# Loading the wide condition and the first modulation blocks without waiting for the first modulation's weights

**Trace summary.** One profiled execution on the slowest core, in us unless ns is written; L12 is line 12 of the kernel. 1 busy time (PEld: TensorE's weight loads), 2 busy tenths in 40 slices (PEclk: granted clock), 3 DMA queues, 4 the chain that ended last, 5 costly groups with the idle time before them and its releaser, 6 DMA issues.

```text
span 2237.3 us, 33627 instructions
## 1 busy us (share of the span) xinstructions
PE 2136.5 (95%) x12626; PEld 1817.2 (81%) x12626; DVE 1342.5 (60%) x2244; ACT 868.5 (39%) x1366; POOL 220.5 (10%) x288
## 2 busy tenths in 40 slices
PE   6999999999999999999999999999999988898998
PEld 3888878987677878988888888888899777788998
DVE  3888775634554647588874366565265554675555
ACT  5332222533552434432222253332244552345553
POOL 0010122000011101210011100001110001001001
PEclk9999999999999999999999999999999999899999
DMA  7555554422120234355553334444333220154555
GB/s 288 188 189 196 194 166 136 133 85 90 43 80 35 71 118 151 123 199 200 192 184 103 115 127 147 142 150 125 98 128 131 93 77 31 59 178 150 187 175 154
DMA packets 95872, 303.86 MB, mean 136 GB/s; under 512 B 10656, under 2 KB 17312, under 8 KB 93856
## 3 DMA queue, kind: packets, MB, share of 16 engines
q1 hardware_dynamic: 76480, 232.96, 31.6%
q0 software_dynamic: 18720, 69.21, 9.0%
q10 hardware_dynamic: 576, 0.34, 0.0%
HBM read 291.99 MB, written 10.49 MB: 135 GB/s over the span
## 4 chain that ended last, share of the span: by engine, by line
PE 56%; DVE 5%; ACT 3%; issue 1%; DMA 1%; DVEq 0%; ACTq 0%; SPq 0%
PE ps L2038 17%; PE ps L2040 16%; PE ps L2039 16%; DVE w_lo L1466 1%; ACT w_hi L833 1%; PE ps L2404 1%; PE ps L2407 1%; PE ps L2415 1%; PE ps L2474 0%; PE ps L2476 0%; PE ps L2226 0%; PE ps L2428 0%; PE ps L2354 0%; PE ps L2285 0%; PE ps L2171 0%
## 5 line engine op out<-in xcount | busy, mean ns | idle before, releaser
L2038 PE MATMUL ps<-h_hi,w_hi 128*128 128x512 f32 (+1 forms) x2176 | 774.5, 356 | 30.5 <-DVE w_lo L1466 11.7
L1466 DVE TENSOR_TENSOR w_lo<-raw,w_hi 128x1024 fp32r<-128x1024 f32 (+2 forms) x416 | 475.7, 1147 | 470.8 <-ACT w_hi L833 466.5
L2040 PE MATMUL ps<-h_hi,w_lo 128*128 128x512 f32 (+1 forms) x2176 | 757.1, 348 | 0.0
L2039 PE MATMUL ps<-h_lo,w_hi 128*128 128x512 f32 (+1 forms) x2176 | 757.0, 348 | 0.0
L833 ACT ACTIVATE w_hi<-raw 128x1024 fp32r<-128x1024 f32 (+2 forms) x416 | 404.6, 974 | 624.3 <-DMA raw<-in_w_down 307.4
L2038 PEld LDWEIGHTS ps<-h_hi,w_hi 128*128 128x128 f32 x2176 | 414.9, 191 | 109.1 <-issue 27.5
L2040 PEld LDWEIGHTS ps<-h_hi,w_lo 128*128 128x128 f32 x2176 | 414.9, 191 | 51.5
L2039 PEld LDWEIGHTS ps<-h_lo,w_hi 128*128 128x128 f32 x2176 | 415.1, 191 | 49.1
L2038 PE MATMUL ps<-a_hi,w_hi 128*128 128x512 f32 (+1 forms) x1050 | 358.5, 341 | 10.4 <-DVE buf_b L1931 4.4
L2039 PE MATMUL ps<-a_lo,w_hi 128*128 128x512 f32 (+1 forms) x1050 | 356.1, 339 | 0.0
L2040 PE MATMUL ps<-a_hi,w_lo 128*128 128x512 f32 (+1 forms) x1050 | 356.0, 339 | 0.0
(11 more groups left out here) (258 smaller groups left out, 1685.3 us busy)
## 6 DMA issues: line engine op xcount, KB each, us to landing
raw<-in_w_up SPq DMA_DIRECT2D x176, 512.0 KB, 3.7
ada<-in_w_ada_t POOLq DMA_DIRECT2D x128, 512.0 KB, 3.9
raw<-in_w_down SPq DMA_DIRECT2D x64, 384.0 KB, 3.1
raw<-in_w_gate SPq DMA_DIRECT2D x48, 512.0 KB, 3.4
raw<-in_w_down SPq DMA_DIRECT2D x64, 320.0 KB, 2.9
raw<-in_w_proj SPq DMA_DIRECT2D x32, 512.0 KB, 3.2
raw<-in_w_merge SPq DMA_DIRECT2D x16, 512.0 KB, 3.7
raw<-in_w_out SPq DMA_DIRECT2D x16, 512.0 KB, 3.3
```

The lines of the kernel that those rows point to most:

```text
L1466: vec.tensor_tensor(w_lo[:, j % RING, 0:cols], raw[:, j, 0:cols], w_hi[:, j % RING, 0:cols].bitcast(F32), ALU.subtract).then_inc(s_lo, 1)
L2038: pe.matmul(out, wh, rows_hi[:, i, c], start=first, stop=False)
L2039: pe.matmul(out, wh, rows_lo[:, i, c], start=False, stop=False)
L2040: return pe.matmul(out, wl, rows_hi[:, i, c], start=False, stop=last)
```

**Old kernel.**

| what | before |
|---|---|
| median of three runs | 2249.1 us (2245.57 to 2251.47) |
| profiled execution, its own time | 2238.95 us |
| span of its profile | 2237.3 us |
| TensorE matmul busy | 2136.5 us (95%) |
| VectorE busy | 1342.5 us (60%) |
| ScalarE busy | 868.5 us (39%) |
| GpSimd busy | 220.5 us (10%) |
| DMA, mean over the span | 136 GB/s, 303.86 MB |

**Task.**

```python
s_lat = silu(c)                 # (1, 1024)
s_ctx = silu(c_ctx)[None]       # (1, 1024)
for l in range(2):
    mod   = s_lat @ w_ada[l] + b_ada[l]     # w_ada[l]: 1024 x 9216
    mod_c = s_ctx @ w_ada[l] + b_ada[l]
    ...
    # each sub-layer: h = rmsnorm(s, g) * (1 + scale) + shift; s = s + gate * f(h)
    x  = ffn_sublayer(x, mx[0:3], ...)
    xc = ffn_sublayer(xc, mc[0:3], ...)
    x, xc = mixer_sublayer(x, xc, mx[3:6], mc[3:6], ...)
    ...
return rmsnorm(x, norm_final)
```

**Patch.** GpSimd's queue no longer waits for the last part of `ada_first` before it issues the load of `c_wide` and those of the first two blocks of `ada`. The three transfers, their sizes, their queue and their order among themselves stay the same, and so do all later waits.

```diff
@@ -781,7 +781,6 @@
                                 .to_broadcast([P, 2, HD]), ALU.mult)
                         last.then_inc(kds.sem, 1)
 
-            pool.wait_ge(s_first[len(FIRST_PARTS) - 1], 16)
             load_c(0)
             load_ada(0, wait=False)
             with pool.Fori(1, KF) as r:
```

**Effect.** The kernel needs nearly the same time, 0.25% more.

The changed kernel takes 2251.36 us (median of 20 runs, 2245.86 to 2256.64) against 2244.94 us for the kernel before (median of 20 runs beside them, 2238.45 to 2251.47). The ratio is 1.0025 with a 95% interval of 1.0015 to 1.0035: slower by 5.6 us, between 3.4 and 7.9 us. (The two medians lie 6.4 us apart; the text goes by the ratio, which comes with an interval.)

The account below looks back on a forecast made before the run. The prediction took the first 35 us to be bound by DMA, with TensorE held by ada_first. It summed 2249.1 + 4.9 = 2254.0 us, range 2249.0 to 2258.0.

Parts of the forecast that it names:

- the one term of the sum: First 35 us: about 2.1 MB of c_wide and ada move ahead of ada_first's last part; 4.9 us at about 425 GB/s.
- Nobody waited for the early data: Behind the early loads: ScalarE reaches the SiLU of c_wide at 50.92 us in program order, so nothing is gained.
- The delay of x: At the start: x lands later, perhaps by 3 us, but that delay ends inside the same wait for ada_first.
- The shift persists: After 29.3 us: everything shifts by 4.9 us; TensorE, busy 95% of the span, has no slack to take it up.
- the four weight blocks of the feed-forward stage: The raw blocks: they come behind ada_first either way; the first two are cast once rows are copied, so give nothing back.
- The strongest other side: Moved bytes served only after the older queue: stays at 2249 us or falls to about 2247; chance of faster 0.04.

**Why the prediction was right.**

The prediction was 5 us slower, from 2.1 MB at 425 GB/s ahead of the transfer that TensorE waits for; measured were 5.6 us (ratio 1.0025, 1.0015 to 1.0035). The mechanism is shown, and the one term of the sum was a little small, 4.9 us where 5.43 us were measured.

- **Main cause.** The first 37 us are bound by full DMA engines, and the first matrix product of the feed-forward stage hangs on the 8 MB of first modulation weights. The change carried 2.1 MB of other data (the wide condition and two blocks of modulation weights, loaded from GpSimd's queue) ahead of their end, and they ended 5.43 us later (their last matmuls started at 34.75 us in place of 29.32). With half of those bytes early the wait for these weights ended 2.74 us later, with twice of them the last matmuls started 10.38 us later, and with three early loads of 16 KB in all, which took next to no engine time, 0.09 us later. In time, twice the bytes gave a ratio of 1.006 (1.0038 to 1.0083).
- **Nobody waited for the early data.** The prediction read from the rows that ScalarE comes to the wide condition only in the order of its own program, and that was so: its SiLU moved back from 50.92 to 56.37 us with the rest, though the data had landed by about 13 us. The next modulation block was then issued at 66.37 us in place of 60.83, since it waits for VectorE.
- **The delay of x.** The prediction put it at perhaps 3 us and said that it ends inside the same wait. It was 1.67 us (first square at 10.79 in place of 9.12 us), and with the early loads held until x had landed, so that the squares started at 9.18 us, the first feed-forward matmul still started at 42.27 us and the ratio was 1.0036 (1.0017 to 1.0056).
- **The shift persists.** The prediction said that TensorE, 95% busy, has no slack to take the shift up. The time bears that out within its interval: 5.44 us at the first feed-forward matmul, 5.6 us (3.4 to 7.9) in the time.
- **The mis-sized term.** Forecast was 4.9 us for the 2.1 MB at 425 GB/s, measured 5.43 us, which is 386 GB/s; with 1.05 MB it was 383 GB/s (2.74 us) and with 4.2 MB 404 GB/s (10.38 us). The moved packets themselves took 5.04 us of all 16 engines. The prediction also had the four weight blocks of the feed-forward stage come behind the first modulation's weights either way. They did not quite: by the start of the last matmuls 0.41 MB of them had come through before the change and 0.56 MB after it, and SyncE's queue took about 0.4 us more. Together that accounts for the 5.43 us; why more of those blocks came through is not shown.
- **The strongest other side**, that the moved bytes would be served only after those of SyncE's older queue, did not happen. The new loads took their share at once: x landed after 9.6 us in place of 7.9, and from 5 to 9.5 us SyncE's queue moved 1.24 MB and GpSimd's 0.61 MB, where SyncE's alone had moved 1.73 MB. By the Trainium skill ("DMA: Bandwidth & Descriptors", Queues, rings and completion order) each DMA engine takes turns between the queues that have work for it; the trace agrees, with those numbers.
- **The absolute time** came out at 2251.36 us in place of 2254.0, mainly because the kernel before measured 2244.94 us beside it and not 2249.1 as in the three runs that the sum started from. That it came so near is in part luck: a start 4.2 us too high and a rise too small offset each other. The range began at the old time itself, so the time alone does not tell the forecast from no change; the ratio and the starts do.

**What to carry to other kernels.**

Before a wait ahead of a load is taken away, look for who waits for that load and for what the DMA engines are doing in the meantime. Where they are full and the critical path hangs on another transfer, a wait on that transfer is an order of priority: here, without it, 2.1 MB that nobody needed for another 40 us cost 5.4 us at the start and 5.6 us (3.4 to 7.9) in the whole time. The Trainium skill ("DMA: Bandwidth & Descriptors", Rules for kernel authors) advises to issue a DMA early and to wait on its semaphore late. In this stretch, at 400 to 437 GB/s, the measurement went the other way; no run here tries the rule where the engines are free.

**What the runs showed of the hardware.**

- Small loads can hold up another queue by far more than their bytes. Early loads of 32 KB in all, 16 columns on 128 partitions, delayed the last part of the first modulation's weights by 1.84 us; loads of 16 KB in whole rows of one partition moved the matmuls behind those weights by 0.09 us. Either way it was 96 packets. Of the 32 KB, the load that spreads the same two rows of 64 bytes over all partitions took 1.17 us of the 16 engines (16 packets, 1.32 us each in the median), two loads with 64 bytes from a row of its own for each partition 0.10 us (32 packets, 0.03 us in the median); why is not shown. Spread in the same way but in rows of 4 KB, the full load of the changed kernel ran at full speed: 128 packets of 8 KB, 0.31 us each, which is 424 GB/s on 16 engines.
- TensorE's waiting for DMA can cost more than the wait. With the load of `c_wide` alone early it idled 2.82 us, its granted clock was 0.50 from 30 to 33 us (1.2 GHz), and the first modulation ended about 0.7 us later than the transfer alone explains. In the changed kernel the clock fell too, to 0.66 on average in the stretch from 25 to 30 us, but it was back at 1.00 from 30 to 33 us, so the last eight matmuls took 1.06 us as before and the loss stayed hidden behind the transfer.
